# An eight-core encoder trunk: the pooling stage's steps in an order of their own on each engine

### What is the reference?

```python
def trunk(x, pool_hist, conv_hist, pos0, norm_mix, norm_mlp, norm_final, ...):
    for i in range(DEPTH):                      # DEPTH = 2
        h = rmsnorm(x, norm_mix[i])
        if i % 2 == 0:
            dx, new_pool = pool_mixer(h, pool_hist, pos0, w_pool, pool_scale)
        else:
            dx, new_conv = conv_mixer(h, conv_hist, w_conv_in, conv_w, w_conv_out)
        x = x + dx
        x = x + sqrelu_mlp(rmsnorm(x, norm_mlp[i]), w_up[i], w_down[i])
    return rmsnorm(x, norm_final), new_pool, new_conv
```

### Which lines change?

The change has four parts.

1. `lanes()` gives each engine a list of its own. A table of letters, `FIRST`, sets the order of the first steps on each engine (220 on PE, 229 on DVE, 132 on ACT, 44 on POOL, 30 on SP); behind them every engine keeps the order of the plan. Steps of one kind keep their order on an engine. `Counts` now counts each semaphore along the list of the engine that raises it.
2. `pool_band` and `pool_mix` become two steps each, one per half, with a count of its own. PE's mixing product of half 0 waits for DVE's cast alone, that of half 1 for ACT's cast alone; before, both waited for both.
3. `w_pool` is loaded in two transfers of 512 KB and folded into `wp_p` in two steps of four operations. SP's pieces wait for the second transfer.
4. SP's loads for the sample tiles (`bands_s`, `gb0`, `identf`, `cw`, together about 1 MB) leave the step `pool_state` and become the step `small_loads`, which stands behind the second piece of chunk 2.

The arithmetic, the number of matmuls and the bytes are the same.

```diff
-            seq.append(("pool_band", POOL_ORDER[tick + 1]))
+            seq.extend(("pool_band", POOL_ORDER[tick + 1], half) for half in range(2))
...
+FIRST = {
+    "pe": [
+        "bbbbmmmmbbbbbmmmmmbbbbbmmmbbbmmbttmtmmuutuuuuuuuttmdddddddbuubbbuummmdddddtuutumuuuuubdbbdddttbbbbbmm",
...
+def lanes(seq):
+    out = {}
+    for e in ("pe", "act", "dve", "pool", "sp"):
+        own = [s for s in seq if e in parts(s)]
+        text = "".join(FIRST.get(e, ""))
+        head, rest = own[:len(text)], own[len(text):]
+        by_kind = {c: [s for s in head if LETTERS[s[0]] == c] for c in set(text)}
+        out[e] = [by_kind[c].pop(0) for c in text] + rest
+    return out
...
-        for i, s in enumerate(seq):
+        for s in lane["pe"]:
...
             elif kind == "pool_mix":
-                t = s[1]
+                t, half = s[1:]
...
-                if t == 16:
-                    e.wait_ge(dve_wp, 5)
+                if t in (16, 17):
+                    e.wait_ge(dve_wps, 4)
                 if t == 0:
-                    e.wait_ge(dve_wp, 1)
-                e.wait_ge(dve_ps, due("dv", ("pool_band", t)))
-                e.wait_ge(act_ps, due("av", ("pool_band", t)))
+                    e.wait_ge(dve_wp, half + 1)
+                if half:
+                    e.wait_ge(act_ps, due("av", ("pool_band", t, 1)))
+                else:
+                    e.wait_ge(dve_ps, due("dv", ("pool_band", t, 0)))
...
             elif kind == "pool_weights":
-                e.wait_ge(in_wpool, 32)
+                e.wait_ge(in_wpool[s[1]], 32 if s[1] == 0 else 16)
                 e.wait_ge(in_gcols, 16)
-                for g in range(4):
+                for g in (2 * s[1], 2 * s[1] + 1):
...
-        e.dma_start(out=wpf, in_=w_pool).then_inc(in_wpool, 16)
+        for half in range(2):
+            e.dma_start(out=wpf[:, 4 * half:4 * half + 4, :], in_=w_pool[:, 4 * half:4 * half + 4, :]
+                        ).then_inc(in_wpool[half], 16)
...
             if kind == "pool_state":
                 e.wait_ge(dve_set, 2)
                 for b in range(4):
                     e.dma_start(out=hsf[32 * b:32 * b + 15, :], in_=spool[b, :, :]).then_inc(in_spool, 16)
+            elif kind == "small_loads":
                 e.dma_start(out=bands[:, OFF_MAINS:NBAND], in_=bands_d[:, OFF_MAINS:NBAND]).then_inc(in_bands_s, 16)
...
             elif kind == "piece":
-                k = C.before[i]["w"]
+                k = C.before["w", s]
                 if k == 0:
-                    e.wait_ge(in_wpool, 32)
+                    e.wait_ge(in_wpool[1], 16)
```

More of the change, by code:

```diff
@@ L239, in plan @@
         if 0 <= tick < n:
-            seq.append(("pool_mix", POOL_ORDER[tick]))
+            seq.extend(("pool_mix", POOL_ORDER[tick], half) for half in range(2))
         settled = set(turned)
@@ new lines, in parts @@
+def parts(s):
+    kind = s[0]
+    if kind == "xload":
+        return ["act"]
+    if kind == "piece":
+        return ["sp", "pool"]
+    if kind in ("pool_weights", "pool_weights_s"):
+        return ["dve"]
+    if kind == "pool_state":
+        return ["sp", "pool"]
+    if kind == "pool_h":
+        return ["act", "dve"]
+    if kind == "pool_band":
+        return ["pe", "act" if s[2] else "dve"]
+    if kind in ("pool_mix", "down", "down_halo", "halo_sum", "cout", "conv_state_in"):
+        return ["pe", "dve"]
+    if kind == "npool":
+        return ["dve", "sp"]
+    if kind == "norm":
+        return ["act", "pool"]
+    if kind == "turn":
+        return ["pe", "dve"] if s[2] == 1 else ["sp"]
+    if kind in ("up", "cin"):
+        return ["pe", "act", "dve"]
+    if kind in ("small_loads", "late_loads"):
+        return ["sp"]
+    if kind == "conv_state_out":
+        return ["pe", "dve", "sp"]
+    return ["act", "pool" if final_on_pool(s[1]) else "dve", "sp"]
@@ new lines, in lanes, with __init__ @@
+def lanes(seq):
[7 more added lines that the diff above has]
+    return out
+class Counts:
+    def __init__(self, lane):
+        self.before = {}
+        self.total = {}
+        for name, who in WHO.items():
+            n = 0
+            for s in lane[who]:
+                self.before[name, s] = n
+                n += raises(s).get(name, 0)
+            self.total[name] = n
@@ L334, in due @@
     def due(self, name, step, k=1):
-        return self.before[self.index[step]][name] + k
+        return self.before[name, step] + k
 def build_program():
@@ new lines, in program_pe @@
+                if half:
+                    e.wait_ge(act_ps, due("av", ("pool_band", t, 1)))
+                else:
+                    e.wait_ge(dve_ps, due("dv", ("pool_band", t, 0)))
+                wp = wp_s if t in (16, 17) else wp_p
+                wait_bank(kp)
+                for gg in range(2):
+                    g = 2 * half + gg
+                    for cb in range(2):
+                        mm = e.matmul(bank(kp)[0:ROWS[t], gg * 256:(gg + 1) * 256],
+                                      dTs[n % 2][:, 2 * g + cb, 0:ROWS[t]],
+                                      wp[:, g, cb, :], start=cb == 0, stop=cb == 1)
@@ L763, in program_act @@
                 n = width(it)
-                kr = C.before[i]["relu"]
+                kr = C.before["relu", s]
                 if kr >= 2:
```

203 lines of the change are left out of this document (108 added, 95 removed).

### What did one profiled run look like?

The page is one execution under the profiler, slowest core; times in us unless marked ns, Lnnn a source line. Parts: engine busy times, 40 slices in busy tenths (PEclk is TensorE's granted clock), DMA queues, the critical chain, the costliest instruction groups (busy, mean ns, idle before and its releaser), DMA issues.

```text
span 1363.1 us, 24588 instructions; the slowest of 8 cores (1357.0 to 1363.1 us)
## 1 busy us (share of the span) xinstructions
PE 1312.1 (96%) x7248; PEld 674.4 (49%) x7248; DVE 847.7 (62%) x1381; ACT 392.8 (29%) x881; POOL 298.1 (22%) x369
## 2 busy tenths in 40 slices
...
DMA packets 68204, 117.88 MB, mean 86 GB/s; under 512 B 41897, under 2 KB 42153, under 8 KB 67954
## 3 DMA queue, kind: packets, MB, share of 16 engines
...
## 4 chain that ended last, share of the span: by engine, by line
PE 91%; DMA 3%; DVE 2%; ACT 2%; issue 1%; POOL 0%; SPq 0%; DVEq 0%; ACTq 0%; POOLq 0%
PE ps L633 37%; PE ps L645 36%; PE ps L681 12%; PE ps L692 4%; DMA X<-wst 2%; PE ps L608 1%; DMA wpf<-w_pool 1%; ACT junk L719 1%; DVE X L903 1%; PE ps L621 1%; PE ps L587 0%; PE ps L656 0%; DVE u L920 0%; POOL hb L973 0%; DVE yb L928 0%
## 5 line engine op out<-in xcount | busy, mean ns | idle before, releaser
L633 PE MATMUL ps<-hT,W 128*128 128x512 bf16 (+2 forms) x2816 | 559.0, 342 | 6.9 <-DVE hT L874 6.4
L645 PE MATMUL ps<-W,aT 128*128 128x512 bf16 x2304 | 557.0, 380 | 0.6 <-DVE aT L884 0.5
L903 DVE TENSOR_TENSOR X<-ps,X 128x512 f32<-128x512 f32 x720 | 469.0, 682 | 11.8 <-PE ps L645 10.9
L884 DVE TENSOR_TENSOR aT<-ps,r 128x512 bf16<-128x512 f32 (+2 forms) x352 | 209.1, 594 | 400.2 <-ACT r L768 395.9
L633 PEld LDWEIGHTS ps<-hT,W 128*128 128x128 bf16 x2816 | 275.8, 98 | 254.1 <-issue 8.8
L768 ACT ACTIVATE r<-ps 128x512 f32<-128x512 f32 (+2 forms) x352 | 182.2, 520 | 755.2 <-PE ps L633 717.2
L645 PEld LDWEIGHTS ps<-W,aT 128*128 128x128 bf16 x2304 | 224.9, 98 | 245.5 <-issue 2.7
L1007 POOL TENSOR_SCALAR W<-stage,gcolsb 128x512 bf16<-128x512 f32 x120 | 83.2, 707 | 517.2 <-PE ps L633 414.3
L681 PE MATMUL ps<-hT,W 128*128 128x512 bf16 (+2 forms) x960 | 193.4, 358 | 0.3
L681 PEld LDWEIGHTS ps<-hT,W 128*128 128x128 bf16 x960 | 93.6, 98 | 95.3 <-issue 1.6
L719 ACT ACTIVATE junk<-X 128x1024 bf16<-128x1024 f32 (+2 forms) x93 | 97.4, 1048 | 17.2 <-DMA X<-xin 6.7
...
## 6 DMA issues: line engine op xcount, KB each, us to landing
stage<-wst SPq DMA_DIRECT2D x152, 512.0 KB, 3.9
X<-xin ACTq DMA_DIRECT2D x18, 512.0 KB, 7.9
y<-yo SPq DMA_DIRECT2D x18, 512.0 KB, 2.7
X<-wst SPq DMA_DIRECT2D x8, 512.0 KB, 11.6
...
hT<-hb SPq DMA_TRANSPOSE x37, 3.1
X<-psb SPq DMA_DIRECT2D x1, 512.0 KB, 8.6
gb0b<-gb SPq DMA_DIRECT2D x1, 512.0 KB, 16.9
```

Of the source, the lines that this page charges most:

```text
L633: mm = e.matmul(bank(kp)[:, 0:n], w_up_of(ci % 2)[:, d, fb * 128:(fb + 1) * 128], hT[:, d, c0:c0 + n], start=d == 0, stop=d == 7)
L645: mm = e.matmul(bank(kp)[0:R, :], aT[it % 2][:, fb, off:off + R], w_down_of(ci % 2)[:, fb, dh * 512:(dh + 1) * 512], start=fb == 0, stop=f ...
L884: e.tensor_tensor(out=aT[it % 2][:, fb, 0:n], in0=bank(kp)[:, 0:n], in1=r_sb[kr % 2][:, 0:n], op=ALU.mult).then_inc(dve_ps, 1)
L903: e.tensor_tensor(out=x, in0=bank(kp)[0:R, :], in1=x, op=ALU.add).then_inc(dve_ps, 1)
```

### How fast was the old version?

| what | value |
|---|---|
| time, median of three runs | 1362.01 us (1361.57 to 1362.53) |
| time of the profiled execution | 1364.63 us |
| span of its slowest core (core 5) | 1363.1 us |
| spans of the eight cores | 1357.0 to 1363.1 us |
| PE busy, core 5 | 1312.1 us, 96% of the span |
| DVE, ACT, POOL busy | 62%, 29%, 22% |
| DMA engines busy, 0 to 80 us | 86% |

### What was predicted before the run?

PE bounds the kernel, busy 1312.1 of 1363.1 us, with idle time and lower clock to win in the first 240 us. Terms -9.8 - 10.4 + 0.6 + 4.1 = -15.5 us from the median 1362.01 gave 1346.5 us, range 1339 to 1356.

### Did it help?

Run time went down by 1.3%.

The changed kernel takes 0.9872 of the time before (95% interval 0.9855 to 0.989): 1344.5 us against 1361.9, a gain of 17.4 us. (In three of its five runs one half of the chip was slower at a lower clock; they stand outside this ratio, and the two others took 1344.32 and 1345.46 us.) Predicted were 1346.5 us, with a range of 1339 to 1356.

What follows compares the result with a forecast made beforehand.

Steps and rivals of the forecast that it cites:

- The start: First 21 us: weight halves land at 14 and 17.5 us, PE starts at 17, first mixing product about 21; no gain.
- ACT's and POOL's chains: Up to `up3.0`: first relu about 44 us, `down0.0` at 52, `up3.0` at 69.4; gain 9.8 us.
- Behind 80 us: 80 to 240 us: waits around transposes go, and 3.2 us of lower clock with them; gain 10.4 us.
- the three waits: PE behind 80 us: 1.11 and 1.96 us around tile 9's transpose and 2.53 us at 146.01; all go.
- the one of `up13`: New wait: DVE's steps of `up13` wait for the last `down` of iteration 11; costs 0.6 us.
- the allowance of 4.1 us: Behind 80 us: long mixing rows with two `dTs` buffers may stop PE once, 2.5 us and 1.6 us of clock.
- The remaining terms: The sum's terms without the allowance: -9.8 up to `up3.0`, -10.4 behind 80 us, +0.6 for `up13`.
- The 3.2 us of clock behind 80 us: 80 to 240 us: 0.02 x 160 us of lower clock, to go with the waits; part of the 10.4 us.
- A: One part alone: the early part gives nothing or the later waits come back elsewhere; 1352.2 or 1352.8 us; chance 0.22.
- B: More gain: no new stop in PE and the first `down` at 50 us; 1340.4 us; chance 0.12.
- D: No effect: transfers set the pace and `up3.0` waits for chunk 1; 1358 to 1363 us; chance 0.08.
- C: Slower by the clock: PE's short early runs keep it at 1.2 GHz up to `up3.0`; 1369 us; chance 0.08.

Runs made afterwards that it cites:

- run 9: The changed kernel with DVE writing `h` of tiles 18, 0 and 1 first, then fold half 0, the cast of band 0, fold half 1: 0.9857 of the time before.
- Run 7: The changed kernel with `w_pool` loaded in one transfer and both folds waiting for it: 0.9896 of the time before.
- Run 3: The changed kernel with the plan's order up to `up3.0` and the new order only behind it: 0.9939 of the time before.
- run 6: The changed kernel with the transpose of tile 9 moved back directly ahead of its `up`, on PE and DVE: 0.9894 of the time before.
- runs 2 and 3: The changed kernel with the new order only up to `up3.0`, and only behind it, the rest in plan's order: 0.9948 and 0.9939 of the time before.

### Why was the prediction right, and where not?

**The start** held. The halves take 11.5 and 15.3 us from issue to landing, `psb` 9.7 by the page where it took 8.6: folds at 14.09 and 18.34 us (landings at 14 and 17.5 predicted), PE's first row at 17.22 (17), the first mixing product at 21.00 (21), against 21.17 before. Only "this part costs and wins nothing" is too kind: run 9 shows that `h` ahead of the fold would have won 2.2 us more.

The Trainium skill (DMA: Bandwidth & Descriptors, "Queues, rings and completion order") has the queues served in turn, a packet each, which I weighed as a rule against splitting. Run 7 agrees with the lateness for the second half only, and not with a loss: on core 7 the first fold starts 1.8 us ahead of the fold of the whole (14.09 against 15.90), the second half's 2.3 us behind it (18.23), and the second is needed later. The sum loses nothing by it.

**ACT's and POOL's chains** held within 1 us: first relu at 44.85 us (44), ahead of it ACT's longest wait for a band product with 3.99 us (3 allowed, for two places); last piece of chunk 0 done at 49.85 (49.9); `down0.0` at 51.59 (52); `up3.0` at 68.51 (69.4). Lost on core 5: 68.51 - 40.1 = 28.4 us instead of 39.1, **10.7 us** against 9.8 predicted; over all cores 9.1. (Three additions of the prediction are slightly off as written: ACT's row names nine casts and counts eight, POOL's 42 + 7.5 gives 49.5, and 52 + 17 gives 69.0. None moves a step by more than 0.6 us.)

**Behind 80 us** the three waits are gone and the one of `up13` has come with 0.75 us (0.6). Run 3 shows that the late order alone takes them away, and run 6 shows for one of them the cause, the distance between a transpose and its `up`.

**The step that failed is the allowance of 4.1 us** for "rows of up to eight mixing halves in sequence, with only two `dTs` buffers". Of the two bounds, nothing and two stops, I took one stop. There is none behind 80 us: PE idles 160 - 158.98 = 1.0 us, and I had said 3 to 5. The long mixing row at 86.68 us, eight halves, runs without a bracket. A stop for `dTs` did come, but early: 2.06 us at 31.64 us, the same on all eight cores, in a stretch that other terms cover. Without the allowance the sum is -19.6, and core 5's span fell by 20.4.

**A second error hid half of it.** The remaining terms, 19.6 us, were read from core 5, whose clock was 0.91 over the first 80 us; on the other cores it was 0.94 to 0.96, and behind 80 us 0.99 and not 0.98. The 3.2 us of clock behind 80 us are the plainest case. The two waits at tile 9 stand in the trace before on all eight cores, but slow rows follow them only on cores 4, 5 and 6. Core 0, before:

```profile
103.72 1.03 PE L633 MATMUL ps<-hT,W 128*128 128x256 bf16 x8 [2.15 <-DVE hT L874]
```

For the mean core the remaining terms are 9.1 and 8.5 us, 17.6. I noted that the profiled execution lay 2.6 us above the median, and still took its gain in full from the median. So an allowance 4.1 too large and gains 2.0 too large gave -15.5 where the mean core shows -17.6 and the ratio -17.4: 2 us off, by two errors of opposite sign. That it is not 4 us off is luck.

**The rivals.** A (one part alone, 1352) fell as the outcome: both parts came, and runs 2 and 3 show what one alone gives, 1356.4 and 1354.5 by their medians. B (1340.4) had its first condition, no new stop, and not its second, `down0.0` at 50 us. D fell with the order's effect; `up3.0` doesn't wait for chunk 1. C fell: I argued against it with "PE just as torn", which was wrong in its premise, as PE is far less torn (5.1 us of stops behind its start against 18.1), and right in its outcome, as the clock over the first 80 us was 0.98 to 1.00.

The Trainium skill (TensorE: Matmul & The Clock Gate, "HAM oscillation — how this bites in real kernels") warns of bursts shorter than the waits between them. Here PE stops for 5.1 of the 25.4 us from its first row to its first `up`, so the waits are shorter than the work between them and the page's condition isn't met; the long fall of C stays away, as the page has it. Short falls come all the same. The wait of 2.06 us near 31 us stands on all eight cores of the changed kernel, and the clock falls behind it on five of them and holds on three. Cores 5 and 7, in the columns of the earlier trace rows:

```profile
31.00:40.00 9.00, 6.92 (x104) 5.72 (x104) 8.67 (x15) 7.01 (x20) 3.96 (x5) 1.00 0.94 340
```

```profile
31.00:40.00 9.00, 7.95 (x103) 6.71 (x104) 8.41 (x15) 6.96 (x19) 3.22 (x4) 0.81 0.99 268
```
